# Hyena's filter computed in the kernel's first stage, with its decay as exponentials of a row of rates

## The edit

The filter's two sine layers, its taps and its eight half spectra move from the attention's steps to the first stage, between the four modulation blocks, where up to 31 idle products stood. The decay is no longer loaded as a 512x512 table: a row of 512 rates is loaded on all partitions, and ScalarE makes four 128x512 exponentials of it, each with its own column of times as the scale. The matrix of the transform is loaded for the filter in the first stage and again for u later. x is loaded to the modulated x's place, normed there, and loaded a second time as the residual, during the attention. The sums and differences of the filter's half spectra are made by GpSimd, from their new places. The constants of the recurrence are computed by VectorE in the first MLP instead of the first stage. Attention's steps then hold, beside the Hyena columns, only the four transposes and eight half spectra of u, and the products with the filter's spectra are placed some steps earlier: `BEHIND` was `{12: product 0, 15: product 1, times 0, times 1}` and is `{9: product 0, 11: product 1, 12: times 0, 13: times 1}`.

```diff
-        decay, dft_in, dft_back = ring_in
+        decay, filter_dft = ring_in[1], ring_in[2]
+        decay_rate = small[:, 0, :]
+        taps_sum, taps_diff = ring_f[:, 1], ring_f[:, 2]
+        dft_in, dft_back = ring_in[1], ring_in[2]
         u_cols, u_spec = ring_f[:, 0], (ring_f[:, 1], ring_f[:, 2])
-        taps_diff = xz[:, 4:8, :]
-
-        hidden1, hidden2 = big[:, 27, 0:256], big[:, 31, 0:256]
+
+        hidden1, hidden2 = big[:, 31, 0:256], big[:, 31, 256:512]
         filter_w = staging
-        k_spec = ([small[:, 6, :], small[:, 7, :], staging[:, 0, :], staging[:, 1, :]], [big[:, 27 + f, :] for f in range(4)])
+        tap_temps = extra[:, 2, :], extra[:, 3, :]
+
+
+        FILTER_USES = [(part, f, odd) for odd in range(2) for f in range(2) for part in range(2)]
+        FILTER_BANKS = (7, 7, 7, 7, 4, 5, 7, 4)
+
+        def k_even(part, f):
+            return h[:, 2 * f + part, :]
+
+        def k_odd(part, f):
+            return h[:, 4 + 2 * f + part, :]
+        k_pair = [[(k_even(part, f), k_minus[:, 2 * f + part, :])[i] for f in range(2) for i in range(2)] for part in range(2)]
+
+        spec_sum = ([small[:, 6, :], small[:, 7, :], staging[:, 0, :], staging[:, 1, :]], [big[:, 27 + f, :] for f in range(4)])
...
-        uses1 += [("u", part, f, odd) for part in range(2) for f in range(2) for odd in range(2)]
-        uses1 += [("tap", t, half) for t in range(4) for half in range(2)]
-        uses1 += [("k", part, f, odd) for f in range(2) for part in range(2) for odd in range(2)]
+        uses1 += [("u", part, f, odd) for f in range(2) for part in range(2) for odd in range(2)]
...
+            load(small[0:33, 6, 0:64], a["pos_w1"], "filter_loaded")
+            load(small[0:33, 7, :], a["pos_z"], "filter_loaded")
+            for r in range(2):
+                load(small[64 * r:64 * r + 64, 6, 64:128], a["pos_w2"], "filter_loaded")
+            load(decay_rate, a["decay_rate"], "decay_loaded")
             for half in range(2):
                 k4 = slice(4 * half, 4 * half + 4)
-                load(h[:, k4, :], a["xT"].rearrange("(k p) t -> p k t", p=P)[:, k4, :], "x_loaded%d" % half)
-            for n in range(CTX_ADA_N):
+                load(xz[:, k4, :], a["xT"].rearrange("(k p) t -> p k t", p=P)[:, k4, :], "x_loaded%d" % half)
+            for r in range(2):
+                load(filter_w[64 * r:64 * r + 64], a["pos_w3"].rearrange("p (a n) -> p a n", a=2), "filter_w_loaded")
+            load_first_ada(0)
+            load(filter_dft, a["dft_in"].rearrange("(k p) f -> p k f", p=P), "dft_loaded")
+            for n in range(1, CTX_ADA_N):
                 load_first_ada(n)
             load_slot(mixed[0], 0)
...
+            eng.wait_ge(S("tap_read").sem, 8)
             load_slot(mixed[0], 1)
...
+            eng.wait_ge(S("fill_out").sem, fill_at["filter", len(FILTER_USES) - 1])
             load_slot(mixed[1], 0)
...
-            eng.wait_ge(slot_done.sem, hy.slot0 + 4)
-            load(decay, a["decay"].rearrange("(k p) t -> p k t", p=P), "decay_loaded")
+            load_stage(hy)
             eng.wait_ge(slot_done.sem, hy.slot0 + 5)
             load(dft_in, a["dft_in"].rearrange("(k p) f -> p k f", p=P), "dft_loaded")
...
-            eng.wait_ge(staging_used.sem, out1.staged0)
-            for r in range(2):
-                load(filter_w[64 * r:64 * r + 64], a["pos_w3"].rearrange("p (a n) -> p a n", a=2), "filter_w_loaded")
-            eng.wait_ge(S("taps_used").sem, 4)
             load_slot(out1, 0)
-            eng.wait_ge(S("fill_out").sem, fill_at["k", 1, 1, 1])
+            eng.wait_ge(S("fill_out").sem, fill_at["u", 1, 1, 1])
             load_slot(out1, 1)
+            eng.wait_ge(S("product_ready").sem, 2)
+            for half in range(2):
+                k4 = slice(4 * half, 4 * half + 4)
+                load(h[:, k4, :], a["xT"].rearrange("(k p) t -> p k t", p=P)[:, k4, :], "x_loaded%d" % half)
...
-                eng.wait_ge(S("fill_read").sem, fill_at["k", part, f, 1])
-                plus, minus = (k_spec[part][2 * f + i] for i in range(2))
-                odd = odd_parts["k", part, f]
-                me.count(g.tensor_tensor(plus, minus, odd, ALU.add).then_inc(me.done.sem, 1), me.done)
-                eng.wait_ge(*me.own())
-                me.count(g.tensor_tensor(minus, minus, odd, ALU.subtract).then_inc(S("filter_sums").sem, 1), S("filter_sums"))
+                if (part, f) == (0, 0):
+                    eng.wait_ge(S("fill_read").sem, fill_at["filter", len(FILTER_USES) - 1])
+                    eng.wait_ge(slot_done.sem, mixed[4].slot0)
+                plus, minus = (k_pair[part][2 * f + i] for i in range(2))
+                me.count(g.tensor_tensor(minus, plus, k_odd(part, f), ALU.subtract).then_inc(me.done.sem, 1), me.done)
+                eng.wait_ge(*me.own())
+                me.count(g.tensor_tensor(plus, plus, k_odd(part, f), ALU.add).then_inc(S("filter_sums").sem, 1), S("filter_sums"))
...
+            def filter_layer(n):
+
+                if n == 0:
+                    eng.wait_ge(L("filter_loaded").sem, L("filter_loaded").next(me, 4))
+                    for r in range(2):
+                        ins = mm(ps[64 * r:64 * r + 64, 4, 0:256], small[0:33, 6, 0:64], small[0:33, 7, r * 256:(r + 1) * 256],
+                                 start=True, stop=True, tile_position=(0, 64 * r))
+                else:
+                    eng.wait_ge(S("sines").sem, 1)
+                    for r in range(2):
+                        rows = slice(64 * r, 64 * r + 64)
+                        ins = mm(ps[rows, 4, 0:256], small[rows, 6, 64:128], hidden1[rows, :],
+                                 start=True, stop=True, tile_position=(64 * r, 64 * r))
+                ins.then_inc(S("small_out").sem, 1)
+
+            def taps(t):
+
+                if t == 0:
+                    eng.wait_ge(L("filter_w_loaded").sem, L("filter_w_loaded").next(me, 2))
+                    eng.wait_ge(S("sines").sem, 2)
+                rows = slice(64 * (t // 2), 64 * (t // 2) + 64)
+                for half in range(2):
+                    if t:
+                        eng.wait_ge(S("tap_read").sem, 2 * t + half - 1)
+                    mm(B(4 + half), hidden2[rows, t % 2 * P:(t % 2 + 1) * P], filter_w[rows, half, :],
+                       start=True, stop=True).then_inc(S("tap_out").sem, 1)
+
+            def filter_spectrum(n):
+
+                part, f, odd = FILTER_USES[n]
+                if n == 0:
+                    eng.wait_ge(L("dft_loaded").sem, L("dft_loaded").next(me))
+                    eng.wait_ge(S("taps_used").sem, 2)
+                if n == 4:
+                    eng.wait_ge(S("taps_used").sem, 4)
+                if 1 <= n <= 3 or n == 7:
+                    eng.wait_ge(S("fill_read").sem, n if n <= 3 else 5)
+                if n == 6:
+                    eng.wait_ge(S("fill_read").sem, 4)
+                src = taps_diff if part else taps_sum
+                at = 256 * part + f * P
+                for t in (2 * odd, 2 * odd + 1):
+                    ins = mm(B(FILTER_BANKS[n]), filter_dft[:, t, at:at + P], src[:, t, :], start=t % 2 == 0, stop=t % 2 == 1)
+                me.count(ins.then_inc(S("fill_out").sem, 1), S("fill_out"))
+
             eng.wait_ge(S("consts_ready").sem, S("consts_ready").next(me))
-            me.count(mm(ps[:, 6, 0:2], ones[0:64, :], lamp[0:64, :], start=True, stop=True).then_inc(S("lam_sums").sem, 1), S("lam_sums"))
+            me.count(mm(ps[:, 6, 0:2], ones[0:64, :], lamp[0:64, :], start=True, stop=True).then_inc(S("small_out").sem, 1), S("small_out"))
+            filter_layer(0)
+            filter_layer(1)
             eng.wait_ge(S("silu_ready").sem, S("silu_ready").next(me))
+            taps(0)
+            first_sum_of(T)
+            taps(1)
             first_ada(0)
-            first_sum_of(T)
-            for n in range(1, CTX_ADA_N):
-                first_ada(n)
-                turn(n - 1)
-                idle_products((0, 10, 7, 0)[n], ps[:, 5, 0:P])
+            filter_spectrum(0)
+            taps(2)
+            filter_spectrum(1)
+            first_ada(1)
+            filter_spectrum(2)
+            turn(0)
+            filter_spectrum(3)
+            taps(3)
+            turn(1)
+            first_ada(2)
+            filter_spectrum(4)
+            filter_spectrum(5)
+            turn(2)
+            first_ada(3)
+            filter_spectrum(6)
             me.count(turn(CTX_ADA_N - 1).then_inc(S("ada_turned").sem, 1), S("ada_turned"))
-            idle_products(14, ps[:, 5, 0:P])
+            filter_spectrum(7)
             slot(mixed[0], 0, xh, xl, next_k)
             slot(mixed[0], 1, xh, xl, context_sum)
...
+            layer_read(0)
+            eng.wait_ge(L("decay_loaded").sem, 16)
+            for t in range(4):
+                act(decay[:, t, :], decay_rate, ACT.Exp, scale=V("decay_time", t)).then_inc(S("decay_ready").sem, 1)
+            act(warm[:], eps12[:], ACT.Sin)
```

(167 more changed lines are left out.)

132 lines of the change are left out of this document (38 added, 94 removed).

## The computation

```python
def _hyena_filter(seq_len, w1, b1, f1, w2, b2, f2, w3):
    t = jnp.linspace(0.0, 1.0, seq_len, dtype=jnp.float32)[:, None]
    ...
    z = jnp.concatenate([t, jnp.cos(ang), -jnp.sin(ang)], axis=-1).astype(w1.dtype)
    hdn = jnp.sin(f1 * (z @ w1 + b1))
    hdn = jnp.sin(f2 * (hdn @ w2 + b2))
    h = (hdn @ w3).astype(jnp.float32).reshape(seq_len, 2, HY_WIDTH)
    ...
    deltas = jnp.linspace(min_decay, max_decay, HY_WIDTH, dtype=jnp.float32)
    h = h * jnp.exp(-t * jnp.abs(deltas)[None, :])[:, None, :]
    return jnp.concatenate([h[:, 0], jnp.zeros((1, HY_WIDTH), jnp.float32), h[:0:-1, 1]], axis=0)

def _long_conv(u, k2, bias):
    ...
    U = jnp.fft.rfft(uf, n=2 * l, axis=1)
    K = jnp.fft.rfft(k2, axis=0)
    y = jnp.fft.irfft(U * K[None], n=2 * l, axis=1)[:, :l]
    return (y + uf * bias.astype(jnp.float32)).astype(u.dtype)

def first_block(...):
    ...
        mod_l = [m[:, None, :] for m in jnp.split(s_lat @ ada_w[i] + ada_b[i], N_MOD, axis=-1)]
        a_lat = _modulate(_rmsnorm(h_lat, norm1_g[i]), mod_l[0], mod_l[1])
        ...
            p_lat = a_lat @ mix_w_in[e] + mix_b_in[e]
            ...
            hy_l = _hyena(p_lat[..., HY_START:], hy_conv_w[e], hy_conv_b[e], _hyena_filter(seq_len, *filt), hy_bias[e])
            y_lat = jnp.concatenate([att_l, hy_l], axis=-1) @ mix_w_out[e] + mix_b_out[e]
```

## Baseline

| what | value |
|---|---|
| time, median of 3 | 2500.11 us (2500.08 to 2500.24) |
| span of the profiled execution | 2495.9 us |
| TensorE busy, whole span | 2433.6 us (98%) |
| VectorE / ScalarE / GpSimd busy | 1708.5 / 991.9 / 164.0 us |
| 0 to 40 us: TensorE / VectorE busy, memory traffic | 22.8 / 25.6 us, 382 GB/s |
| 240 to 345 us: TensorE / VectorE / ScalarE / GpSimd busy | 93.2 / 71.4 / 46.4 / 39.9 us |
| granted clock in 240:270, 270:300, 300:328, 328:345 | 0.92, 0.94, 1.00, 1.00 |
| one 128x512 product or sum of the taps on VectorE | 0.69 us |

### One profiled run, no edit

How to read it: one execution, slowest core, us unless ns; L and a number is a source line. 1 busy time by engine, 2 the same in 40 slices (tenths; PEclk the granted TensorE clock), 3 DMA queues, 4 the chain that set the end, 5 groups by cost and what they waited for, 6 DMA issues and landing times.

```text
span 2495.9 us, 28198 instructions
## 1 busy us (share of the span) xinstructions
PE 2433.6 (98%) x11057; PEld 1952.2 (78%) x11057; DVE 1708.5 (68%) x2247; ACT 991.9 (40%) x1332; POOL 164.0 (7%) x236
## 2 busy tenths in 40 slices
PE   7999899999999999999999999999999999999998
PEld 4876368888888888888778788888877787888887
DVE  7985687865658955668987785554699876733334
ACT  4244334522423522333855443122348554421221
POOL 0100240000000000000000000000001000000000
PEclk9999999999999999999999999999999999999999
DMA  8431003555552454553211235554532112223222
GB/s 331 174 115 59 17 30 119 191 182 202 177 208 82 161 182 164 173 174 125 91 62 56 79 107 163 175 185 150 178 120 78 53 47 85 101 78 117 87 89 86
DMA packets 67291, 315.42 MB, mean 126 GB/s; under 512 B 7223, under 2 KB 14775, under 8 KB 45144
## 3 DMA queue, kind: packets, MB, share of 16 engines
q1 hardware_dynamic: 41816, 221.34, 25.6%
q0 software_dynamic: 25344, 92.29, 11.5%
HBM read 311.50 MB, written 2.10 MB: 126 GB/s over the span
## 4 chain that ended last, share of the span: by engine, by line
PE 80%; DVE 11%; ACT 3%; issue 3%; DMA 2%; SPq 0%; POOL 0%; DVEq 0%; ACTq 0%
PE psum L780 22%; PE psum L782 22%; PE psum L781 22%; PE psum L1286 3%; PE psum L1011 2%; PE psum L1271 1%; DVE w_lo L2081 1%; DMA big<-in_ada_first 1%; PE psum L1067 1%; PE psum L1157 1%; PE psum L954 1%; DMA w_raw<-in_w 1%; PE psum L1342 1%; ACT w_hi L1468 1%; DVE cols L2404 1%
## 5 line engine op out<-in xcount | busy, mean ns | idle before, releaser
L2081 DVE TENSOR_TENSOR w_lo<-w_raw,w_hi 128x2048 fp32r<-128x2048 f32 (+1 forms) x192 | 419.0, 2183 | 320.7 <-ACT w_hi L1468 318.2
L780 PE MATMUL psum<-x_hi,w_hi 128*128 128x512 f32 x1568 | 617.0, 393 | 7.4 <-DVE w_lo L2081 5.3
L782 PE MATMUL psum<-x_hi,w_lo 128*128 128x512 f32 x1568 | 610.3, 389 | 0.0
L781 PE MATMUL psum<-x_lo,w_hi 128*128 128x512 f32 x1568 | 610.1, 389 | 0.0
L1468 ACT ACTIVATE w_hi<-w_raw 128x2048 fp32r<-128x2048 f32 (+1 forms) x192 | 350.5, 1825 | 490.2 <-DMA w_raw<-in_w 489.5
L781 PE MATMUL psum<-hidden_lo,w_hi 128*128 128x512 f32 (+1 forms) x971 | 375.4, 387 | 0.0
L780 PEld LDWEIGHTS psum<-x_hi,w_hi 128*128 128x128 f32 x1568 | 294.4, 188 | 73.4 <-DVE w_lo L2081 8.9
L780 PE MATMUL psum<-hidden_hi,w_hi 128*128 128x512 f32 (+1 forms) x907 | 351.2, 387 | 0.0
L782 PE MATMUL psum<-hidden_hi,w_lo 128*128 128x512 f32 (+1 forms) x907 | 350.5, 386 | 0.0
L781 PEld LDWEIGHTS psum<-x_lo,w_hi 128*128 128x128 f32 x1568 | 294.4, 188 | 63.6 <-issue 3.1
L782 PEld LDWEIGHTS psum<-x_hi,w_lo 128*128 128x128 f32 x1568 | 294.3, 188 | 61.3
(11 more groups left out here) (496 smaller groups left out, 3440.8 us busy)
## 6 DMA issues: line engine op xcount, KB each, us to landing
w_raw<-in_w SPq DMA_DIRECT2D x160, 1024.0 KB, 4.9
ada_w<-in_ada POOLq DMA_DIRECT2D x158, 512.0 KB, 3.9
w_raw<-in_w SPq DMA_DIRECT2D x32, 704.0 KB, 4.0
big<-in_ada POOLq DMA_DIRECT2D x18, 512.0 KB, 5.4
big<-in_ada_first SPq DMA_DIRECT2D x8, 1024.0 KB, 13.0
extra<-in_w_uq SPq DMA_DIRECT2D x8, 384.0 KB, 3.2
residual<-in_xT SPq DMA_DIRECT2D x2, 1024.0 KB, 6.8
cond_row<-in_c_row SPq DMA_DIRECT2D x4, 512.0 KB, 4.7
```

The lines of the kernel that those rows point to most:

```text
L780: mm(o, w_h, x_h, start=first, stop=False)
L781: mm(o, w_h, x_l, start=False, stop=False)
L782: return mm(o, w_l, x_h, start=False, stop=last)
L2081: v.tensor_tensor(wl[:, r, 0:n], raw[:, r, 0:n], wh[:, r, 0:n].bitcast(f32), ALU.subtract).then_inc(w_split.sem, 1)
```

## Expected

The prediction took the start as bound by the first modulation matrices' loads and the attention by busy TensorE, with VectorE as the floor after the move. 25 us gained less 13 us lost gave 12 us gained: 2488 us, range 2476 to 2502.

## Measured

New time over old: 1.0051, so slower.

With the change the kernel takes 2512.95 us (median of 4; 2500.18 us for the kernel before, beside it). The ratio is 1.0051, 95% interval 1.0037 to 1.0065: 12.8 us slower, where 12 us faster was forecast.

A forecast was written before the change was run, and what follows sets the result against it.

The forecast's parts named there:

- The gain in the attention: Attention, about 240 to 345 us: taking the filter's taps, spectra and waits, together about 30 us, off TensorE gains 25 us.
- the 60 us of VectorE's remaining work: Attention: VectorE's busy 71.4 us less 11.5 us for the taps leaves about 60 us, plus waits, as the floor.
- the removed groups: Attention, off TensorE: taps 9.5 us, spectra 7.8 + 7.7 us, about 1 us of waits for each of some eight evictions.
- The loss in the first stage: Start: modulation comes near 49 us, where it was at 35; counted as 13 us lost, shifting the first dense product.
- a last row of taps near 40 us: Start, VectorE: angle reductions (4 us) and four rows of taps (12 us) among sums, reciprocal and norming of x.
- 9 us of TensorE's work behind it: Start, after the last row of taps: two spectra (4 us), last modulation product (1.9 us), one more spectrum (2 us), the turn.
- 6 us in it for three spectra behind the last row: Start, TensorE: spectra 4 and 5 (4 us) ahead of the last modulation product, one more spectrum (2 us) behind it.
- The loads: Start: 1.9 MB added ahead of the last modulation block, 5 us at 382 GB/s, said not to be the longer arm.
- The stated other side, 2506 us: Start loses 20 us, with spectra at half clock after idle stretches; VectorE-paced attention gives back only 14; slower given 0.14.

## Looking back

### Why the prediction was wrong

The prediction was that moving the filter out of the attention gains 25 us there and costs 13 us in the first stage: 2488 us. Measured were 2513 us, and 2500 before. The main cause of the slowdown is a small part of the change: VectorE's products of the spectra, placed some steps earlier. With them alone put back the kernel took 2500.3 us, 12.6 us less. Two terms of the sum missed, and both show in the trace.

**The gain in the attention: 25 us forecast, 10 us obtained.** The step that failed: the gain was counted from the work that leaves TensorE, with the 60 us of VectorE's remaining work as a floor for the whole stretch. What the new places of the products do in the single steps was put at nothing. The change put product 0 behind step 9, product 1 behind step 11, and the sums of the spectra behind steps 12 and 13. In these steps TensorE has no work of the filter or of u left to fill in, and each step is a chain of maximum, exponential and weights, on VectorE and ScalarE, with the next scores waiting. VectorE's side work there stood in the chain of waits with its whole length: 8.9 us for product 0, 4.1 us for product 1 and twice 2.5 us for the sums, 18 us in all. Product 0 also fell beside GpSimd's products: its operations took 1.64 us instead of 0.69, it delayed the next maximum by 8.9 us instead of 4.1, and TensorE sat idle for 11.2 us. With only these products put back to steps 12 and 15, TensorE waited 1.9 us at that place, and the attention, from its first product of weights and values to the transforms back, took 109.1 us instead of 122.3 (132.1 before the change). So the change of the attention is worth 23 us there when the products keep their old places. That is close to the 25 forecast, but not by a sum that gives it: the removed groups are 25.0 us of work and, by their rows, 3.2 us of waits, not some 8, and what VectorE would keep back of them was never worked out.

How the 13.2 us divide was not tested by a run. By the lengths in the traces, 4.8 us are product 0 made alone instead of beside GpSimd, and 9.2 us are product 1 and the sums, which left the steps for the tail; there they run beside TensorE's last products of weights and values. That makes 14.0 us, near the 13.2 measured.

That operations of the two engines slow each other down agrees with the Trainium skill (GPSIMD Engine Reference, Specifications), which says that GpSimd's SBUF interfaces are shared with VectorE and contend with VectorE instructions that have two SBUF inputs or run in a two-port mode. Here the two-input product went from 0.69 to 1.64 us, and GpSimd's own (L705) from 1.27 to 1.59 us. The 128x768 scaling with one tensor input went from 0.62 to 1.71 us; no run here shows whether it ran in a two-port mode.

**The loss in the first stage: 13 us forecast (the forecast's own points, 35 and 49 us, make it 14), 22 us measured.** The forecast added up VectorE's work to a last row of taps near 40 us, and put 9 us of TensorE's work behind it: modulation at 49 us. The second part was right: from the end of the last row (47.4 us) to the modulation (57.2 us) it took 9.8 us. The step that failed is the first: TensorE's own work ahead of the last row was put at nothing. From 18.3 us on TensorE is never free. Ahead of the modulation it makes eight tap products in 11.3 us (3.75 + 3.71 + 1.91 + 1.91) and seven of the eight half spectra in 13.2 us, between modulation blocks that used to wait for their loads. The chain of waits is TensorE's for 92.5% of 16 to 58 us. VectorE waited 1.44, 0.92 and 3.80 us for tap products, which stood behind all this, and so the last row ended at 47.4 us, not 40.

With the filter's products cut to 32 columns (the rest of the filter left out) and idle products in the waits, the last row ended at 43.4 us and the modulation came at 49.25 us instead of 57.2; the kernel took 2503.3 us, 9.7 less than the changed one. So at least 8 of the 22 us are TensorE's serial time for the filter, the doubled lengths of its first rows of taps (below) included. It may be more, as the idle products stand in that kernel's chain with 9.4 us. That 49.25 us is also the forecast's 49 is chance: the forecast has 6 us in it for three spectra behind the last row, and in this kernel they are narrow. How the other 14 us divide between VectorE's rows of taps, the order of the modulation blocks behind them and the idle products is not shown.

**The clock was a part of this.** Behind its waits of 7.0 and 4.0 us for the sine layers TensorE's products took twice their later length, the lower of its two levels (1.2 and 2.4 GHz): rows of taps took 3.75 and 3.71 us, later ones 1.91, and the first modulation block 3.50 us, later ones 1.83. That is 5.3 us above the later lengths. It is read from the lengths, as the granted clock of this stretch stands at 1.00 in the profile. With idle products in those waits the lengths fell to 1.98 and 1.90 us and the modulation came 2.6 us earlier, though the first row of taps began 2.8 us later behind them (2509.8 us, a difference in time that is not clear of noise by itself). The narrow products without idle ones brought only 4 us (ratio to before 1.002 to 1.004), with them 9.7 (1.0000 to 1.0019). That fits work taken off TensorE being partly lost again when what remains runs at half clock; the lengths in the narrow kernel alone are not read, so this is argued, not shown. The Trainium skill (TensorE: Matmul & The Clock Gate, Part 1) puts it that the throttled state is the default and that activity releases it; the two lengths of the same tap products agree.

**What was right.** The loads weren't the limit: TensorE waited for no load in the first stage after the change, where it had waited 11.5 us before. The order of work behind the last row of taps was read rightly, and it was a lever: with the last two modulation blocks ahead of four spectra, and the products in their old steps, the kernel took 2493.0 us, 7.3 less than without that order and 0.3% faster than before the change (ratio 0.9970, 0.9961 to 0.9980). The stated other side, 2506 us by a start that loses 20 us and an attention that gives back 14, named the right two terms, but its reason for the start was only in part so: the rows of taps and the first modulation block took twice their later length, while the spectra took 1.9 us each, their full-clock length. The attention gave back less still, for a reason that it didn't name.

**The balance of the measured outcome.** The first stage costs 22 us, and the attention would give back 23; the early products take 12.6 us of that away, which is the whole slowdown. With them put back the time is that of before (ratio 0.9998, 0.9988 to 1.0007). What stays open: what the lower clock in the attention costs by itself, and 2 to 3 us behind the attention. The granted clock is 0.62 of full from 303 to 330 us with the change and 0.81 with the products put back, but a run meant to separate it, with 84 idle products in TensorE's longest wait, held TensorE too long and took 2517.6 us. The chain of waits has no piece of TensorE from 303.7 to 343.8 us, so by that reading its doubled lengths there (2.05 us for a product of the scores, elsewhere 1.02) cost little.

### What to carry to other kernels

Work that is moved out of a crowded stage must be added up on the engine that receives it, in that engine's own order: a stage that waited for loads has room only until its waits are full, and what the next stage needs first belongs ahead of what only fills. When fill work leaves a chain of short dependent steps, those steps become bound by the engines between which they pass their results, and side work there costs its full length (here 18 us in the chain of waits); leave it for the tail, and don't put it beside GpSimd's work. Before blaming the move, put back each small thing that was changed along with it.

### What the runs showed of the hardware that was not expected

- VectorE's 128x512 product of two SBUF tensors in f32 took 1.64 us while GpSimd was multiplying and 0.69 us alone; the 128x768 scaling 1.71 against 0.62 us. GpSimd's own 128x512 product took 1.59 us beside VectorE and 1.27 us alone.
- Cutting the tap and spectrum products of the first stage, 26.6 us of TensorE's work, to 32 columns gave 4 us; with idle products in TensorE's waits it gave 9.7 us.
- An idle 128x128 product in f32 costs 0.24 us at full clock (14 in 3.37 us), so 84 of them are 20 us, more than the wait of 11.2 us that they were to fill.
